# Another order of the front of an encoder block: squares in place, and the last two groups' gated products taken group by group

## What was changed

Three things change. The squares of x are written into `hT` at the place where `xn` writes later, so their ring falls away, and `xs` and `xm` of a group run in eights. The order of `front_order` is new: the rotary sines (`sine`, ScalarE) stand between the squares of group 0; `cu(0,0)` and `ug(0,0)` stand ahead of group 1's sums; their tanh and `glu` (`gated`) stand between `xr(1)` and `xn(1)`; groups 2 and 3 are taken one after the other, behind `kva`, `kr` and `qa` of groups 0 and 1. Six of the first fourteen `dg` move behind the pairs. And the two weight transfers for `cu(0,0)` and `ug(0,0)` no longer wait for x of group 1.

```diff
     def xs(g, cs):
         for c in cs:
-            square(("xs", g, c), g != 1 or c < 4)
+            square(("xs", g, c), False)
         do("xs", g, cs)
 
     def xm(g, cs):
@@ -150,24 +150,27 @@
             if c == 0:
                 t.use(("xst", g), turn["n"] % 8)
                 turn["n"] += 1
-            event = t.full(("xst", g)) if c == 7 else t.up("sts")
-            if g != 1 or c < 4:
-                t.ends("sq", t.at[("ring", ("xs", g, c))], event)
         do("xm", g, cs)
 
     def xr(g):
         t.mark(("xr", g), "rs")
         F.append(("xr", g))
 
-    def pairs(g, cs, between=None):
-        for c in cs:
-            out(("cu", g, c))
-            if between:
-                between()
-            out(("ug", g, c))
-            n = t.ring("t", ("ug", g, c), NT)
-            t.ends("t", n, t.free(("cu", g, c)))
-            do("glu", g, (c,))
+    def products(g, c, between=None):
+        out(("cu", g, c))
+        if between:
+            between()
+        out(("ug", g, c))
+
+    def gated(g, c):
+        n = t.ring("t", ("ug", g, c), NT)
+        t.ends("t", n, t.free(("cu", g, c)))
+        do("th", g, (c,))
+        do("glu", g, (c,))
+
+    def pair(g, c, between=None):
+        products(g, c, between)
+        gated(g, c)
 
     def kva(g):
         square(("kva", g))
@@ -209,6 +212,8 @@
     for c in range(8):
         xs(0, (c,))
         xm(0, (c,))
+        if c in (3, 6):
+            F.append(("sine", c // 4))
     xr(0)
     do("xn", 0, range(8))
     t.use(("mods", 0), turn["n"] % 8)
@@ -216,76 +221,84 @@
     F.append(("mods0",))
     do("h", 0, range(8))
     xs(1, range(8))
+    products(0, 0)
     xm(1, range(8))
     xr(1)
+    gated(0, 0)
     do("xn", 1, range(8))
     do("h", 1, range(8))
-    for c in range(4):
-        pairs(0, (c,))
-        if c == 3:
-            xm(2, range(4))
-            xs(2, range(4, 8))
-        pairs(1, (c,))
-        if c == 2:
-            xs(2, range(4))
-    xm(2, range(4, 8))
+    pair(0, 1)
+    pair(1, 0)
+    pair(1, 1)
+    pair(0, 2)
+    xs(2, range(8))
+    pair(1, 2)
+    xm(2, range(8))
     xr(2)
-    do("xn", 2, range(8))
-    for a in (0, 2):
-        b = a + 1
-        kva(a)
-        kva(b)
-        rmsk(a)
-        kr(a)
-        rmsk(b)
-        if a == 0:
-            do("h", 2, range(8))
-        kr(b)
-        if a == 0:
-            xs(3, range(4))
-            out(("qa", 0, 0))
-            xm(3, range(4))
-            xs(3, range(4, 8))
-            out(("qa", 0, 1))
-            xm(3, range(4, 8))
-            xr(3)
-            qs(0, 0)
-            qs(0, 1)
-        else:
-            qa(a, 0)
-            qa(a, 1)
-        small("kn", a, (0,))
-        qst(a)
-        small("kn", a, (1,))
-        if a == 0:
-            pairs(2, (0,))
-            do("xn", 3, range(4))
-            small("kn", 0, (2, 3))
-            small("v", 0, (0, 1))
-            do("xn", 3, range(4, 8))
-            small("v", 0, (2, 3))
-            do("h", 3, range(4))
-            qa(1, 0)
-            qa(1, 1)
-            pairs(2, (1,), lambda: qst(1))
-            do("h", 3, range(4, 8))
-            do("dg", 0, (0, 1))
-            small("kn", 1, (0, 1))
-            n = 2
-            for i, (g, c) in enumerate(((3, 0), (3, 1), (2, 2), (2, 3), (3, 2), (3, 3))):
-                pairs(g, (c,))
-                do("dg", 0, range(n, n + 2))
-                n += 2
-                if i == 1:
-                    small("kn", 1, (2, 3))
-                elif i > 2:
-                    small("v", 1, {3: (0,), 4: (1,), 5: (2, 3)}[i])
-        else:
-            qa(3, 0)
-            small("kn", 2, (2,))
-            qa(3, 1)
-            small("kn", 2, (3,))
-            small("v", 2, range(4))
+    products(0, 3)
+    do("xn", 2, range(4))
+    gated(0, 3)
+    do("xn", 2, range(4, 8))
+    pair(1, 3)
+    do("h", 2, range(8))
+    kva(0)
+    kva(1)
+    rmsk(0)
+    kr(0)
+    rmsk(1)
+    kr(1)
+    qa(0, 0)
+    qa(0, 1)
+    xs(3, range(8))
+    pair(2, 0, lambda: qst(0))
+    pair(2, 1)
+    xm(3, range(8))
+    xr(3)
+    small("kn", 0, (0, 1))
+    products(2, 2)
+    do("xn", 3, range(4))
+    gated(2, 2)
+    small("kn", 0, (2, 3))
+    small("v", 0, (0, 1))
+    products(2, 3)
+    do("xn", 3, range(4, 8))
+    gated(2, 3)
+    do("h", 3, range(8))
+    small("v", 0, (2, 3))
+    qa(1, 0)
+    qa(1, 1)
+    pair(3, 0, lambda: qst(1))
+    do("dg", 0, (0, 1))
+    small("kn", 1, (0, 1))
+    pair(3, 1)
+    do("dg", 0, (2, 3))
+    small("kn", 1, (2, 3))
+    small("v", 1, (0,))
+    pair(3, 2)
+    do("dg", 0, (4, 5))
+    small("v", 1, (1, 2))
+    pair(3, 3)
+    do("dg", 0, (6, 7))
+    small("v", 1, (3,))
+    kva(2)
+    kva(3)
+    rmsk(2)
+    kr(2)
+    rmsk(3)
+    kr(3)
+    do("dg", 0, (8, 9))
+    qa(2, 0)
+    qa(2, 1)
+    small("kn", 2, (0,))
+    qst(2)
+    small("kn", 2, (1,))
+    do("dg", 0, (10, 11))
+    qa(3, 0)
+    small("kn", 2, (2,))
+    qa(3, 1)
+    small("kn", 2, (3,))
+    do("dg", 0, (12, 13))
+    small("v", 2, range(4))
...
-                    e.wait_ge(s["wv"], 16)
+                    e.wait_ge(s["win0"], 16)
...
-                for half in range(2):
-                    for g in (a, a + 1):
-                        shuffle(e, g, half, (0, 1), "zsa")
+                for i in range(4):
+                    shuffle(e, a + (i // 2 if a else i % 2), i % 2 if a else i // 2, (0, 1), "zsa")
...
-            e.wait_ge(s["xl10"], 16)
             for i in (1, 5, 2, 6, 3, 7, 4, 8, 0):
+                if i == 2:
+                    e.wait_ge(s["xl10"], 16)
                 if i == 0:
-                    e.wait_ge(s["xl5"], 32)
+                    e.wait_ge(s["xl3"], 32)
...
-                        if kind == "cu" and label[2] == 0:
-                            e.wait_ge(s["hw"], 8 * g + k + 1)
+                        if kind == "cu" and label[2] == 0 and k % 4 == 0:
+                            e.wait_ge(s["hw"], 8 * g + k + 4)
...
```

More of the change, by code:

```diff
@@ L757, in _ @@
             for a in (0, 2):
-                for half in range(2):
-                    for g in (a, a + 1):
-                        shuffle(e, g, half, (2, 3), "zsb")
+                for i in range(4):
+                    shuffle(e, a + (i // 2 if a else i % 2), i % 2 if a else i // 2, (2, 3), "zsb")
             load(("mod", 16), wada_d[16])
@@ L860, in _ @@
                     need(T.at[("sq", ("xs", g, c))])
-                    e.matmul(bank(b), ones[:, :], sqt(("xs", g, c)), start=(c == 0),
-                             stop=(c == 7)).then_inc(s["sts"] if c < 7 else full, 1)
+                    m = e.matmul(bank(b), ones[:, :], sqt(("xs", g, c)), start=(c == 0), stop=(c == 7))
+                    if c == 7:
+                        m.then_inc(full, 1)
                 elif kind == "mods0":
@@ L1087, in _ @@
                                  bias=modT[:, c:c + 1]).then_inc(s["hw"], 1)
-                elif kind == "ug":
-                    tanh(label, "fr%d" % T.bank[label][0])
+                elif kind == "th":
+                    ug = ("ug",) + label[1:]
+                    tanh(ug, "fr%d" % T.bank[ug][0])
                 elif kind == "kva":
@@ L1277, in _ @@
                         e.wait_ge(s["zsb%d%d" % (g % 2, c // 2)], 128)
-                    if g == 1 and c == 0:
-                        need(T.full(("xst", 1)))
                     i = T.tile[("t", ("ug", g, c))][0]
```

10 lines of the change are left out of this document (5 added, 5 removed).

## The computation

```
h = rms_norm(x, g_norm_mix) * (1 + scale_m) + shift_m      # scale, shift from silu(c) @ w_ada
q_a, kv_a, k_rope, conv_in, gate_logits = split(h @ w_in)  # latents, rotary key, convolution input
kv = rms_norm(kv_a) @ w_kv_up                              # keys and values
u, u_gate = split(conv_in);  z = u * sigmoid(u_gate)       # the gated pairs
z = depthwise_conv(z, width 31);  z = silu(layer_norm(z)) @ w_conv_out
merged = sigmoid(g_a) * attention(...) + sigmoid(g_b) * z;  x = x + gate_m * (merged @ w_out)
```

## The kernel as it stood

| | us |
|---|---|
| median of 3 runs (lowest, highest) | 1200.68 (1200.41, 1201.10) |
| span of the profiled execution, slowest core (core 6) | 1199.2 |
| the other cores' spans | 1194.6 to 1199.0 |
| TensorE busy in that span | 1107.9 |

### Profiler output for the unedited kernel

One profiled execution on the slowest core, in us unless ns is written; L12 is line 12 of the kernel. 1 busy time (PEld: TensorE's weight loads), 2 busy tenths in 40 slices (PEclk: granted clock), 3 DMA queues, 4 the chain that ended last, 5 costly groups with the idle time before them and its releaser, 6 DMA issues.

```text
span 1199.2 us, 17400 instructions; the slowest of 8 cores (1194.6 to 1199.2 us)
## 1 busy us (share of the span) xinstructions
PE 1107.9 (92%) x5205; PEld 480.2 (40%) x5308; DVE 581.7 (49%) x723; ACT 544.3 (45%) x713; POOL 177.9 (15%) x331
## 2 busy tenths in 40 slices
PE   1498899899999999999989999999999989999995
PEld 0243344333443333444434444444444434444442
DVE  5627864798855655445444334112734543433113
ACT  1556375999999998322731111113222721111112
POOL 1116410000110001221111111111111111111101
PEclk9999999999999999999989999999999989999998
DMA  9985130001432222996545455455994556555524
GB/s 168 173 196 106 27 61 9 10 18 19 71 60 47 36 36 28 154 203 109 71 57 84 71 79 74 64 81 91 204 199 73 71 71 80 79 71 73 73 31 140
DMA packets 69317, 100.98 MB, mean 84 GB/s; under 512 B 20976, under 2 KB 28656, under 8 KB 69232
## 3 DMA queue, kind: packets, MB, share of 16 engines
q0 software_dynamic: 41024, 68.99, 39.1%
q1 hardware_dynamic: 27776, 30.10, 9.9%
q10 hardware_dynamic: 432, 0.79, 0.2%
HBM read 153.21 MB, written 8.39 MB: 135 GB/s over the span
## 4 chain that ended last, share of the span: by engine, by line
PE 84%; ACT 6%; DMA 4%; issue 3%; DVE 2%; POOL 0%; POOLq 0%; ACTq 0%; DVEq 0%; SPq 0%
PE psb L1017 24%; PE psb L814 20%; PE psb L1030 13%; PE psb L942 9%; PE psb L960 8%; PE psb L877 4%; DMA KV<-w_ada_c 3%; PE psb L921 3%; ACT U L1126 2%; PE psb L971 1%; ACT xha L1126 1%; PE psb L847 1%; DMA U<-x_t 1%; DVE hT L1261 1%; ACT U L1145 1%
## 5 line engine op out<-in xcount | busy, mean ns | idle before, releaser
L1126 ACT ACTIVATE U<-psb 128x1024 bf16<-128x1024 f32 x171 | 169.6, 1021 | 10.2 <-PE psb L942 9.3
L1017 PE MATMUL psb<-U,KV 128*128 128x512 bf16 x691 | 160.9, 387 | 11.5 <-ACT U L1145 10.5
L942 PE MATMUL psb<-U,KV 128*128 128x512 bf16 x500 | 149.0, 377 | 9.2 <-ACT xha L1126 4.0
L1062 ACT ACTIVATE tt<-psb 128x512 f32<-128x512 f32 x93 | 55.5, 597 | 209.9 <-PE psb L1017 117.3
L1377 DVE RECIPROCAL tt<-psb 64x512 f32<-64x512 f32 x32 | 107.4, 3355 | 76.7 <-PE psb L960 76.3
L1399 DVE SCALAR_TENSOR_TENSOR U<-psb,small,U 128x512 f32<-128x512 f32 x64 | 48.0, 751 | 152.3 <-PE psb L1030 125.8
L1017 PEld LDWEIGHTS psb<-U,KV 128*128 128x128 bf16 x704 | 69.7, 99 | 100.7 <-issue 22.2
L960 PE MATMUL psb<-U,KV 128*128 128x512 bf16 x333 | 99.6, 378 | 0.9 <-ACT U L1126 0.4
L1017 PE MATMUL psb<-U,wr 128*128 128x512 bf16 x439 | 97.4, 379 | 0.5
L1126 ACT ACTIVATE xha<-psb 128x1024 bf16<-128x1024 f32 x85 | 86.8, 1021 | 4.0 <-PE psb L942 3.8
L1062 ACT ACTIVATE wq<-psb 128x512 f32<-128x512 f32 x50 | 29.8, 596 | 111.5 <-PE psb L1017 72.6
(11 more groups left out here) (185 smaller groups left out, 1438.7 us busy)
## 6 DMA issues: line engine op xcount, KB each, us to landing
KV<-w_gu_c POOLq DMA_DIRECT2D x44, 256.0 KB, 4.4
U<-x_t SPq DMA_DIRECT2D x32, 256.0 KB, 8.1
wr<-w_ada_c POOLq DMA_DIRECT2D x32, 256.0 KB, 5.9
U<-x_t SPq DMA_DIRECT2D x16, 512.0 KB, 17.2
out<-U SPq DMA_DIRECT2D x29, 256.0 KB, 5.2
wr<-w_gu_c POOLq DMA_DIRECT2D x28, 256.0 KB, 4.7
KV<-w_ada_c POOLq DMA_DIRECT2D x4, 1024.0 KB, 31.2
KV<-w_gate_c POOLq DMA_DIRECT2D x16, 256.0 KB, 7.2
```

The lines of the kernel that those rows point to most:

```text
L942: m = e.matmul(bank(2 * (N % 2) + i), kT[:, hd, kt * 128:(kt + 1) * 128], qT[:, hd, :], start=True, stop=True)
L1017: m = e.matmul(bank(b), w[:, k, :], m2T[:, k, hcol(g)], start=(k == 0), stop=(k == 7))
L1062: e.activation(out=tiles[i], in_=bank(T.bank[label][0]), func=AF.Tanh, scale=0.5).then_inc(s[sem], 1)
L1126: e.activation(out=pT[N % NPT], in_=PSB[N % 2][:, :], func=AF.Exp, scale=ATTN_SCALE).then_inc(s["exp"], 1)
```

## A guess before measuring

The prediction took TensorE's waits and low clock before the first convolution block as what counts. Start +5.8, middle -10.6 and tail +6.5 gave +1.7 us on 1200.7, so 1202.4, range 1197.5 to 1206.5.

## On the chip

The edit hardly moved the run time (+0.44%).

| | before | after |
|---|---|---|
| median of the runs, us | 1200.67 | 1206.14 |
| span of the profiled execution, us | 1199.2 (core 6) | 1203.4 (core 5) |
| ratio of the times, 95% interval | | 1.0044 (1.0031 to 1.0058) |

By the ratio the changed kernel is slower by 5.3 us, 0.44%. One of its six executions was in a slower state (1394.7 us, with a lower granted clock on four cores); medians here and in the table of the experiments are over all executions, ratios leave such ones out, and without it the median is 1205.5. The time lies in the predicted range (1197.5 to 1206.5), near its upper end. The likeliest case, 1202.4, was not what happened.

What follows compares the result with a forecast made beforehand.

Steps and rivals of the forecast that it cites:

- The likeliest case: Whole kernel: 1202.4 us, within what the measurement can tell from no change; the forecast as worked out had 40 in 100.
- The second rival: Low clock lasts twice as long behind the two long waits, 1.7 us more at each: 1205.8, 16 in 100.
- the start: Up to the first latents: loses 5.8 us, with TensorE waiting 4.7 and 1.1 us for h(1).
- The low clock at `cv(0)`: At the first convolution block: after TensorE idles near 5 us, the clock falls and costs 1.7 us.
- the middle: From the first to the third latents: gains 10.6 us, with one wait left, for h(3) ahead of cu(3,0).
- the 0.5 charged there for squares: Before the first latents: 0.5 us in which TensorE meets ScalarE's squares.
- The squares in place: Squares of x written in place in hT: cost nothing and, by themselves, give nothing.
- The tail: Third latents to first convolution block: loses 6.5 us, 4.8 of wait at cv(0) behind VectorE's dg and 1.7 of low clock.
- Shuffles and later loads: Front's queues: loads come earlier than before, x is needed later, shuffles wait on their group's glu; nothing charged.
- The clock granted in full: First pair, restart near 66 us and convolution's start all run at 2.4 GHz: 1197.7, 20 in 100.
- That the middle doesn't fill: Between first and third latents, half of 11.8 us of idle time and low clock stays: 1206.0, 12 in 100.
- the rival of 3 in 100: ScalarE's table switches cost a drain of about 1.38 us beside the load, 4.1 us more in all: 1206.5, 3 in 100.

Runs made afterwards that it cites:

- dg(12,13) back: Fastest order but one (group 1's sums first, weights late, moved dg behind cv blocks), with dg(12,13) again behind qn(2): ratio 0.9946 to the kernel before.
- early weights: Kernel before, with only the first pair's weights no longer waiting for x of group 1: 1205.29 us, ratio 1.0031 to the kernel before.
- dg late: Changed kernel with dg 8 to 13 made behind cv(0) to cv(3) instead of before the casts of v(2): 1200.64 us, ratio 0.9992 to the kernel before.
- the glu's move: Changed kernel with the first pair's tanh and glu behind xn and h of group 1: 1206.12 us, ratio 1.0037 to the kernel before.

## Afterwards

### Why the prediction was right or wrong

**The result.** Slower by 0.44% had 40 in 100, and the range held it. The likeliest case, no change to tell, was wrong. The second rival (1205.8, 16 in 100) comes closest to the time of 1206.1, but this is in part luck. Its mechanism is there: both falls of the clock lasted twice as long, 6.8 us for 3.4. Its price isn't. It put 1.7 us more on the first pair and 1.7 more on `cv(0)`. Measured is 0.9 more on the first pair, 0.7 more at `h(1)` and 0.5 more at `cv(0)`, as part of the longer falls lay in the waits.

**The steps that missed.** Against the forecast of +1.7 the account has +3.7. The largest part is the start, 1.5 us too small. The low clock at `cv(0)` cost 2.2 where 1.7 was charged, the wait there 5.3 for 4.8, and the middle gave 0.5 more. The price of 1.7 came from falls that lay behind waits of 1.92 and 3.05 us, with TensorE at work all through. "dg(12,13) back" shows the same price at `cv(0)`, 1.7 behind a wait of 2.33. With 5.22 us of wait the fall is twice as long and the price only 0.5 higher, as a third of it is over before the wait ends. At `h(1)` there are 100 matmuls from 70.06 to the first latents, 21.6 us, in 23.6, so 2.0 were lost where 1.3 were charged; the 0.5 charged there for squares did not appear. Another 1.6 us of the measured 5.3 lies in none of these terms. The squares in place, which the prediction put at nothing, cost 2.0 us on the kernel before, and may be in it; no run shows this for the changed kernel.

**The start**, +7.3 for +5.8 on the slowest cores, and +5.7 in the mean of all eight. Measured, with the prediction in brackets: first pair at 51.27 (50.8), end of the sums 59.25 (57.7), Exp done at 60.8 (59.3), tanh at 62.7 (61.3), `glu` at 63.5 (62.1), four chunks of `h(1)` near 67.0 (65.9), all at 69.9 (68.7), waits 4.5 and 1.0 (4.7 and 1.1). Every link of the walk is there, some 1.1 to 1.6 us late from the first pair on. The lateness comes in with that pair: it starts 0.5 late, as the modulation does, and its 16 matmuls are all but the last few at half speed, 6.1 us to the sums where 5.15 was charged. The predicted load and tanh between Exp and `h(1)` are there too. What it left out is that the early weights delay x of group 1 by about 2.7 us (11.9 against 9.2). The changed kernel hides this: its last square ends near 55.6, and the sums start at 57.36 behind the first pair. It shows where the order doesn't hide it: "early weights" alone cost 3.7 us on the kernel before. The sentence that all the squares of group 1 lie under the modulation's transfer was wrong as well: those squares run from 47.49 to 55.6 in the changed kernel and end at 52.9 before.

**The middle**, -11.1 for -10.6: right, with one wait (1.45 and 0.27, expected 1.9 and 0.4) and no fall of the clock.

**The tail**, +5.3 at `cv(0)` for +4.8, and 2.2 of low clock for 1.7. The wait is 5.22, released by a cast, with four `dg` ahead of it. "dg late" takes both away, 7.3 us, and pays 1.0 behind `cv(0)`: 6.3, measured 6.2.

**The queues and in-place squares.** Shuffles and later loads made no wait in the front. Squares in place gave nothing, as the prediction says, but they weren't free: alone they cost 2.0 us (1.1 to 3.1).

**The other rivals.** The clock granted in full (1197.7) is out: at both long waits the clock fell, on every core. That the middle doesn't fill is out too.

**The table load's drain.** The rows have the load at 60.78, 1.28 long, and the tanh at 62.07. The Trainium skill, "ScalarE: Activation LUTs", on what ACT_TABLE_LOAD costs, has about 1.38 us more for a drain. No such gap is here: the measurement decides, and the rival of 3 in 100 is out.

**The clock at the start.** The Trainium skill, "TensorE: Matmul & The Clock Gate", Part 1, has a varying number of slow matmuls at a kernel's start. The rows agree in kind: the first 96 matmuls of the pairs took 22.00 us in one kernel (core 3) and 23.81 in another (core 1), 1.3 and 3.1 over full speed.

What stays open: how much of the 2.7 us of the glu's move reaches the time (0.8 to 1.1 by the ratios, 1.8 at the first latents of one profile), why squares in place cost 1 to 3 us, and the 1.6 us between the account and the ratio.
